# The first two experts' products and gather reordered on TensorE, the gate's products first, and two loads in smaller pieces, in a streamed mixture-of-experts block

### Which function is being tuned?

```python
def expert_ffn(xb, w_gu, b_gu, w_d, b_d):
    gu = xb @ w_gu + b_gu
    gate = jnp.minimum(gu[..., :EXPERT_FF], SWIGLU_LIMIT)
    up = jnp.clip(gu[..., EXPERT_FF:], -SWIGLU_LIMIT, SWIGLU_LIMIT)
    glu = gate * jax.nn.sigmoid(SWIGLU_ALPHA * gate)
    return ((up + 1.0) * glu) @ w_d + b_d

def reference(x, ...):
    h = rms_norm(x, g_attn_norm[l])
    x = x + token_mixer(h, ...)        # two attention branches, merged, w_o
    h = rms_norm(x, g_ffn_norm[l])
    x = x + moe_ffn(h, ...)            # top 4 of 32 experts, weighted sum of expert_ffn
    return rms_norm(x, g_final)
```

### Which lines change?

TensorE's program for the first four experts is written out ahead of the loop (the loop then begins at its second turn), and in it the back half of the first gather is done behind the second chunk of the first expert, and no longer ahead of the first. VectorE copies the turned routing weights ahead of its part of that gather. In the fourth chunk of every expert but the last, both gate products come ahead of both up products, and ScalarE copies the gate result as soon as it is full and then the up result, which VectorE copied before. Of the first expert of each pair, one of the four scatter products now stands between the two groups of transposes. The first half of the 17th load is issued in pieces of 256, 256 and 512 KB instead of two of 512 KB, and the last 512 KB of the last down rows in two pieces of 256 KB. In the last expert, ScalarE copies the front of the result when that is full.

```diff
-LAST_GU = ((0, 2, 4), (0, 2, 3, 4))
-LAST_ROWS = ((0, 2, 4), (0, 2, 3, 4))
+LAST_GU = ((0, 4, 8), (0, 4, 6, 8))
+LAST_ROWS = ((0, 4, 8), (0, 4, 6, 7, 8))
+IN_TURN = ((0, 0), (0, 1), (1, 0), (1, 1))
+GATES_FIRST = ((0, 0), (1, 0), (0, 1), (1, 1))
+PIECE_ENDS = ((0, 2, 4), (0, 1, 2, 4))
...
             if n in IN_PIECES:
-                for q in range(2):
-                    sp.wait_ge(piece_used[IN_PIECES.index(n)], q + 1)
-                    part = slice(SLOT // 4 * q, SLOT // 4 * (q + 1))
+                ends = PIECE_ENDS[IN_PIECES.index(n)]
+                for lo, hi in zip(ends, ends[1:]):
+                    sp.wait_ge(piece_used[IN_PIECES.index(n)], hi)
+                    part = slice(SLOT // 8 * lo, SLOT // 8 * hi)
...
+                    act.wait_ge(gate_full, n + 1)
+                    nc.scalar.activation(raw[:, 0, :], gate_bank, ACT.Copy).then_inc(raw_ready, 1)
                     if r == rounds - 1:
                         act.wait_ge(chunk_done, it * (UNROLL * PER_E) + (u * PER_E + 4))
...
-                    nc.scalar.activation(raw[:, 0, :], gate_bank, ACT.Copy).then_inc(raw_ready, 1)
+                    nc.scalar.activation(raw[:, 1, :], up_bank, ACT.Copy).then_inc(raw_up_ready, 1)
...
-                act.wait_ge(chunk_done, it * (UNROLL * PER_E) + UNROLL * PER_E)
+                act.wait_ge(last_front_full, 1)
...
-        take_gather(0)
         bank_full(dve, "wT")
         nc.vector.tensor_copy(pw[0:NE, :], bank[2][0:NE, 0:SEQ]).then_inc(read[2], 1)
         was_read(dve, "wT")
         dve.sem_inc(p_ready, 1)
+        take_gather(0)
...
-                    nc.vector.tensor_copy(raw[:, 1, :], up_bank).then_inc(raw_up_ready, 1)
...
         gather(0, 0)
-        gather(0, 1)
...
-                        for k in range(2):
-                            f = 2 * ch + k
-                            for j, b in ((0, gate_bank), (1, up_bank)):
+                        for k, j in GATES_FIRST if ch == 3 and not ending else IN_TURN:
+                            f, b = 2 * ch + k, (gate_bank, up_bank)[j]
...
+                            if f == KT - 1 and j == 0:
+                                ins.then_inc(last_gate_full if ending else gate_full, 1)
...
+                        if first and not redone and i == 0 and ch == 1:
+                            gather(0, 1)
...
                         ins.then_inc(turned, 1)
+                        if i % 2 == 0 and j == 0:
+                            scatter(it, i, 0, (0,))
...
                     if i % 2 == 0:
-                        scatter(it, i, 0)
+                        scatter(it, i, 0, (1,))
                         scatter(it, i, 1)
...
                             for c, lanes in halves:
+                                if r == 0 and of_last:
+                                    last_rows_here(half, j, c)
...
-                            if u == 0 and last and half == 0 and j < 2:
-                                ins.then_inc(piece_used[1], 1)
+                                if u == 0 and last and half == 0 and j < 2:
+                                    ins.then_inc(piece_used[1], 1)
...
+                            if half == 1 and j == 3 and c == 0:
+                                ins.then_inc(last_front_full, 1)
...
-            with pe.Fori(0, NE // UNROLL - 1) as it:
+            turn(0, False, True)
+            with pe.Fori(1, NE // UNROLL - 1) as it:
                 turn(it, False)
             turn(NE // UNROLL - 1, True)
```

More of the change, by code:

```diff
@@ L292, in build @@
     last_gu_here = [[sem(f"last_gu_here{h}{k}") for k in range(2 + h)] for h in range(2)]
-    last_down_here = [[sem(f"last_down_here{h}{k}") for k in range(2 + h)] for h in range(2)]
+    last_down_here = [[sem(f"last_down_here{h}{k}") for k in range(2 + 2 * h)] for h in range(2)]
+    last_front_full = sem("last_front_full")
     last_gate_full = sem("last_gate_full")
@@ L363, in build @@
     raw_up_ready = sem("raw_up_ready")
+    gate_full = sem("gate_full")
     turned = sem("turned")
@@ L617, in _ @@
             for k, (lo, hi) in enumerate(zip(ends, ends[1:])):
-                part = slice(SLOT // 4 * lo, SLOT // 4 * hi)
+                part = slice(SLOT // 8 * lo, SLOT // 8 * hi)
                 sp.dma_start(expert_slot(n % BODY)[:, part], src[:, part]).then_inc(here[k], 16)
@@ L1831, in experts, with scatter @@
             redone = rounds > 1
-            def scatter(it, i, t):
+            def scatter(it, i, t, parts=(0, 1)):
                 pe.wait_ge(y_ready, it * (2 * m) + (2 * i + 1))
@@ L1841, in scatter, with last_rows_here @@
                     pe.wait_ge(x_kept, 4)
-                for half in range(2):
+                for half in parts:
                     mm(bank[4 + 2 * t + half], pw[:, t * P:t * P + P],
                        ysb[:, half * 512:half * 512 + 512], False, False)
-            def last_rows_here(half, j):
-                if j in LAST_ROWS[half]:
-                    pe.wait_ge(last_down_here[half][LAST_ROWS[half].index(j)], 16)
+            def last_rows_here(half, j, c):
+                if 2 * j + c in LAST_ROWS[half]:
+                    pe.wait_ge(last_down_here[half][LAST_ROWS[half].index(2 * j + c)], 16)
             def spread_gain(row4, b):
@@ L1862, in experts, with turn @@
                 gather(1, 1)
-            def turn(it, final):
+            def turn(it, final, first=False):
                 for i, (u, r) in enumerate(body):
@@ L1886, in turn @@
                             expert_chunk_here(pe, it, u * PER_E + ch)
-                        for k in range(2):
-                            f = 2 * ch + k
-                            for j, b in ((0, gate_bank), (1, up_bank)):
[L1890 to L1897, removed]
+                        for k, j in GATES_FIRST if ch == 3 and not ending else IN_TURN:
+                            f, b = 2 * ch + k, (gate_bank, up_bank)[j]
+                            if r == 0 and of_last and ch >= 2 and 2 * (2 * k + j) in LAST_GU[ch - 2]:
+                                pe.wait_ge(last_gu_here[ch - 2][LAST_GU[ch - 2].index(2 * (2 * k + j))], 16)
+                            for c, lanes in halves:
+                                ins = mm(b[lanes, :].rearrange("p (q e) -> p q e", e=4), xg[:, f, own],
+                                         hidden(gate_up(u * PER_E + ch)[:, k, j * FF:(j + 1) * FF], c),
+                                         f == 0, f == KT - 1)
                                 if u == 0 and last and f == 0:
                                     ins.then_inc(piece_used[0], 1)
+                            if f == KT - 1 and j == 0:
+                                ins.then_inc(last_gate_full if ending else gate_full, 1)
                         if last:
@@ L1937, in turn @@
                         for j in range(4):
-                            if r == 0 and of_last:
-                                last_rows_here(half, j)
-                            elif r == 0 and j == 0:
+                            if r == 0 and not of_last and j == 0:
                                 if u * PER_E + 4 + half == IN_PIECES[1]:
-                                    pe.wait_ge(pieces_here[1], 32)
+                                    pe.wait_ge(pieces_here[1], 48)
                                 expert_chunk_here(pe, it, u * PER_E + 4 + half)
                             for c, lanes in halves:
+                                if r == 0 and of_last:
+                                    last_rows_here(half, j, c)
                                 ins = mm(out_bank[lanes, :], av[:, 2 * j + half, :],
@@ L1962, in last_expert @@
                             pe.wait_ge(last_av, 2 * half + j // 2 + 1)
-                        if r == 0:
-                            last_rows_here(half, j)
                         for c, lanes in halves:
+                            if r == 0:
+                                last_rows_here(half, j, c)
                             ins = mm(outs[c][lanes, :], av[:, 2 * j + half, :],
```

### Where does the old version spend its time?

One profiled execution on the slowest core, in us unless ns is written; L12 is line 12 of the kernel. 1 busy time (PEld: TensorE's weight loads), 2 busy tenths in 40 slices (PEclk: granted clock), 3 DMA queues, 4 the chain that ended last, 5 costly groups with the idle time before them and its releaser, 6 DMA issues.

```text
span 1090.2 us, 13362 instructions
## 1 busy us (share of the span) xinstructions
PE 1036.3 (95%) x5341; PEld 508.4 (47%) x5341; DVE 296.5 (27%) x576; ACT 249.3 (23%) x480; POOL 47.0 (4%) x95
## 2 busy tenths in 40 slices
PE   9999999999999999999999989898989898999997
PEld 7979997443434343434343434343433334343432
DVE  5677775221212121212111112121211011111213
ACT  5766665210111111101111111011101111111113
POOL 3062210000000000000000000000000000000000
PEclk9999999999999999999999999999999999999999
DMA  9942699999999999999999999999999999999995
GB/s 331 354 162 78 232 339 367 391 424 434 429 428 434 429 434 430 434 432 434 428 436 428 429 434 430 434 430 435 428 436 428 430 433 430 435 424 426 429 423 242
DMA packets 31160, 431.90 MB, mean 396 GB/s; under 512 B 3035, under 2 KB 4118, under 8 KB 15382
## 3 DMA queue, kind: packets, MB, share of 16 engines
q1 hardware_dynamic: 30816, 431.01, 93.8%
q0 software_dynamic: 240, 0.42, 0.2%
q10 hardware_dynamic: 70, 0.02, 0.0%
HBM read 430.39 MB, written 1.05 MB: 396 GB/s over the span
## 4 chain that ended last, share of the span: by engine, by line
PE 64%; DMA 31%; DVE 2%; ACT 1%; issue 1%; another core or an unknown queue 0%; SPq 0%; DVEq 0%; ACTq 0%
PE psum L1491 61%; DMA ring<-in_w_gu 31%; PE psum L1922 2%; ACT small L933 1%; PE psum L1667 0%; DMA x<-in_x 0%; PE psum L1909 0%; DVE small L1411 0%; DVE small L1412 0%; DVE small L1401 0%; DVE small L1406 0%; PE psum L1744 0%; DVE small L1408 0%; DVE ring L1447 0%
## 5 line engine op out<-in xcount | busy, mean ns | idle before, releaser
L1491 PE MATMUL psum<-ring,x 128*64 128x512 f32 x2048 | 462.1, 605 | 20.0 <-DMA ring<-in_w_gu 19.9
L1491 PEld LDWEIGHTS psum<-ring,x 128*64 128x64 f32 x2048 | 149.2, 139 | 314.2 <-issue 294.6
L1491 PE MATMUL psum<-ring,small 128*64 128x512 f32 (+1 forms) x1056 | 228.5, 586 | 0.7 <-DVE ring L1285 0.3
L1399 DVE COPY small<-psum 128x512 f32<-128x512 f32 x31 | 21.4, 691 | 470.1 <-PE psum L1491 470.1
L1491 PEld LDWEIGHTS psum<-ring,small 128*64 128x64 f32 (+1 forms) x1056 | 71.5, 136 | 144.3 <-issue 126.4
L933 ACT ACTIVATE small<-psum 128x512 f32<-128x512 f32 x31 | 18.5, 597 | 379.6 <-PE psum L1491 379.6
L944 ACT ACTIVATE x<-psum 64x512 f32<-64x512 f32 x62 | 36.6, 591 | 262.7 <-PE psum L1491 262.0
L1491 PE MATMUL psum<-h_hi,w 128*128 128x256 f32 x384 | 78.7, 295 | 0.0
L1491 PE MATMUL psum<-small,hn 128*128 128x128 f32 x512 | 62.9, 282 | 0.0
L1491 PEld LDWEIGHTS psum<-h_hi,w 128*128 128x128 f32 x384 | 61.9, 191 | 0.6 <-issue 0.2
L1491 PE MATMUL psum<-x,small 128*128 128x512 f32 x136 | 61.3, 593 | 0.9 <-DVE x L1443 0.9
(11 more groups left out here) (253 smaller groups left out, 675.2 us busy)
## 6 DMA issues: line engine op xcount, KB each, us to landing
ring<-in_w_gu SPq DMA_DIRECT2D x48, 4096.0 KB, 45.3
ring<-in_w_down SPq DMA_DIRECT2D x24, 4096.0 KB, 43.8
ring<-in_w_gu SPq DMA_DIRECT2D x28, 2048.0 KB, 31.6
ring<-in_w_down SPq DMA_DIRECT2D x13, 2048.0 KB, 15.0
ring<-in_w_in SPq DMA_DIRECT2D x6, 2048.0 KB, 16.9
ring<-in_w_gu SPq DMA_DIRECT2D x6, 1024.0 KB, 27.0
ring<-in_w_o SPq DMA_DIRECT2D x2, 2048.0 KB, 8.6
ring<-in_w_down SPq DMA_DIRECT2D x4, 1024.0 KB, 34.1
```

Of the source, the lines that this page charges most:

```text
L1399: nc.vector.tensor_copy(raw[:, 1, :], up_bank).then_inc(raw_up_ready, 1)
L1491: return nc.tensor.matmul(o, lhsT, rhs, start=start, stop=stop, skip_group_check=True)
```

### How fast was the old version?

| what | value |
|---|---|
| measured time, median (lowest to highest) | 1093.86 us (1093.71 to 1095.02) |
| time of the profiled execution, its span | 1092.03 us, 1090.2 us |
| TensorE busy / DMA engines' traffic | 95% of the span / 431.90 MB |
| granted clock of TensorE, mean | 0.99 |
| bandwidth between 300 and 400 us | 432 GB/s, DMA share 1.00 |
| first long wait of TensorE for weights in the chain | 581.71 us |

### Faster or slower?

The kernel needs nearly the same time, 0.32% more.

The changed kernel takes 1096.38 us (median of 9 runs, 1094.96 to 1097.95); the kernel before, in the same runs, 1093.64 us (1091.89 to 1095.02). The ratio is 1.0032, with a 95% interval of 1.0023 to 1.0040: slower by about 3.5 us by the ratio, 2.7 by the medians. The profiled execution of after took 1097.01 us with a span of 1095.1 us. It is a slower one of its kernel and that of before a faster one of its kernel, so between the two traces lie 4.9 us, more than the change costs; differences inside one stretch are the safer reading.

A forecast was written before the change was run, and what follows sets the result against it. The prediction took the weight stream as the bound from about 205 us on. Its terms, -0.75 + 1.4 + 0.8 = +1.4 us with 0 for the tail, stood behind a forecast of 1094.9 us, range 1092.2 to 1096.6.

The forecast's parts named there:

- no change: Whole kernel: time within 0.2% of the kernel before, chance 0.65; slower by over 0.2% had 0.18, faster 0.17.
- bound by the weight stream from about 205 us on: From about 205 us: DMA engines hold 432 GB/s, TensorE asks faster, so its savings in the loop only lengthen later waits.
- the first products start 0.75 us earlier: First expert's start: products need only the front gather half, start near 194.2 instead of 194.92; term -0.75 us.
- the third chunk comes some 2.1 us later: First expert: half gather and copy before the third chunk delay the 15th and 16th loads; dry queue, +1.4 us.
- the first down rows come some 1.8 us later: First expert's down rows: delayed although the earlier gate copy gives back 0.7 us; another +0.8 us of dry queue.
- the tail gains and loses nothing: Behind the last weights: finer down rows remove no wait, the earlier copy is hidden behind VectorE's; 0 us.
- The strongest other way: Around the first expert: deeper backlog makes the later third chunk free, earlier start fills dry stretches; 1091.5 us; faster by over 0.2% had 0.17.

### Why the sign was right, the size was half, and "no change" was the wrong call

The main cause of the slowdown is the move of the back half of the first gather behind the second chunk. With that move alone on the kernel before (the first turn written out and VectorE's order changed to match), the kernel took 1095.88 us against 1092.62, a ratio of 1.0034; with all of the change but that move, the written-out turn and VectorE's order still in it, 1092.79 us, a ratio of 1.0004. The move holds back the third chunk's products, the slots they free come later, and the queue of weights runs dry: between 208 and 209 us the DMA engines move 16 GB/s instead of 459, and from 195 to 230 us the stream leaves 5.8 us unused instead of 3.0 (5 us at 432 GB/s counted as full use of 5 us).

Point by point:

- That the kernel is bound by the weight stream from about 205 us on, so that TensorE's savings in the loop are worth nothing: right. Doing the gate products of the fourth chunk first took away 23.0 us of waits for ScalarE, and waits for weights grew from 19.9 to 34.5 us with no time gained. The reverse holds too: 42 more products of TensorE in six later turns (11.0 us busy) left the time as it was (a ratio of 1.0029 against 1.0032).
- That the first products start 0.75 us earlier, worth 0.75 us: right for the start, too much for its worth. They start 3.35 us behind the first gather's own start instead of 4.08; as that gather starts 0.24 us later in this trace, 0.49 us remain (194.43 against 194.92), and the stream from 195 to 205 us gains (327 - 288 + 353 - 351) x 5 / 432 = 0.47 us.
- That the third chunk comes some 2.1 us later and leaves a dry queue of 1.4 us: right in cause, and near in size partly by luck. The third chunk's products begin at 204.38, 2.5 us behind 194.92 + 13.95 / 2 = 201.9, and the stretches from 205 to 215 us lose 1.6 us against before. But the sum had the queue empty 4.9 us behind the issue of the 14th load at 201.3, at 206.2, until the 15th goes out at 207.6. In the trace the data last to about 208 (377 GB/s from 207 to 208), and the 15th load goes out at 208.08: there is hardly any time without a load issued. The loss is that of starting again: 16, 262 and 279 GB/s in the three microseconds from 208 on, 1.7 us against 432. The kernel with the gather move alone has 262, 213 and 115 GB/s from 207 on, with its load issued at 207.77, and loses 1.6 us there.
- That the first down rows come some 1.8 us later and that this costs 0.8 us: this is the step that failed. The delay is about right: 2.1 us (first products at 216.38 against 214.29), though by the prediction's own terms, 2.1 less the 0.7 that the earlier gate copy gives back, it would have been 1.4; the third chunk came 2.5 us later, and the copy gave back 0.5. The cost, a term that came without a working, is too small: the stretches from 215 to 230 us lose 13, 90 and 42 GB/s against before, (13 + 90 + 42) x 5 / 432 = 1.7 us, twice the forecast. The low rate stands where little is left to move: between 220.07 and 223.51 us no load is issued. Of the 6.3 MB issued since the queue was empty at 208 us, 5.0 MB had moved by 222 us and 5.3 by 223 us, so 1.3 and 1.0 MB are outstanding (an estimate from the GB/s of each microsecond), and 315 GB/s move. Why it is so low stays open. It is not the 256 KB pieces: with pieces of 512 KB the stretch from 220 to 225 us has 349 GB/s, while with the gather ahead and the 256 KB pieces it has 442. A short queue by itself is not enough either: the kernel with the gather move alone issues its loads at 220.28 and 223.71 us, has 1.2 and 0.7 MB outstanding by the same estimate, and moves 406 GB/s in that stretch. It loses 1.0 us from 215 to 230 and another 1.0 from 240 to 300 us, so the loss comes to about the same in the end (6.1 us unused against 5.8) but stands elsewhere.
- That the tail gains and loses nothing: right, 24.3 and 24.2 us from the last wait for weights to the end.
- The sum was -0.75 + 1.4 + 0.8 = +1.4 us, and with the terms as measured in this stretch it is -0.5 + 1.6 + 1.7 = +2.8 us. The 1094.9 us given lie only 1.0 us above the 1093.86 known of the kernel before, less than the sum itself, and no reason is given for the difference. The measured median, 1096.38 us, lies in the range of 1092.2 to 1096.6, but half the size was enough to call "within 0.2%" where the ratio is 1.0032.
- The strongest other way, a backlog deeper than the issue times suggest that swallows the delay: it did not happen. The backlog lasted some 1.8 us longer than the sum had it, to 208 instead of 206.2, and still ended as the next load went out.

The Trainium skill, "DMA: Bandwidth & Descriptors", section "Anatomy of one DMA — SWDGE (gpsimd) path", puts a fixed cost of some 2.0 us on every transfer, mostly for confirming that the last byte has landed. It is written for another issuing path than SyncE's, and no run here takes that cost apart. By such a cost alone, kernels that issue the same loads at the same distances would move the same. From 220 to 225 us the kernel with the gather move alone has 406 GB/s and the full change with pieces of 512 KB has 349, with the same loads 3.43 us apart (220.28 and 223.71, 219.88 and 223.31), so it does not explain the low rate there.

In these traces the DMA share is no measure of the stream: 0.97 goes with 340 GB/s from 220 to 225 us of the kernel after and with 406 GB/s from 215 to 220 us of the kernel before, and 1.00 with 315 GB/s from 223 to 224 us and with 431 GB/s from 300 to 400 us of the kernel after. The Trainium skill, "Perfetto Trace Analysis", section "Identifying the Most-Contended Engine", says to judge DMA by HBM utilization instead of occupancy; the trace agrees.

What else stays open: whether the gate-first order is worth a few tenths in the first expert. With all of the change but the gather move, first products to first down products take 18.87 us (195.80 to 214.67) instead of 19.37 (194.92 to 214.29), 0.5 us less, but the time does not show it within its interval.

### What carries over to other kernels?

In a kernel bound by a stream that refills slots as they are used, TensorE's time counts only while the ring is full, that is, until consumption has run ahead of the stream; there a delay between one slot used up and the next can cost time of the stream (here 2.5 us of delay cost 2.8 us), and later it is free (here 11.0 us of added products). So order the work there by when slots come free, not by when the first product can start: 0.5 us of earlier start was bought with third to sixth slots that came free 2.1 to 2.6 us later. When the room in the queue is counted, do not let it run to zero: a load issued just as the queue ran empty cost 1.6 to 1.7 us here before the stream was back at its rate. And give a term like the first down rows' a working and room in the range; its 0.8 us were 1.7.

### What did the runs show of the hardware that was not expected?

- The stream can fall below its rate before it is dry. These are two stretches of the kernel after, both with products running all the time:

```profile
222.00:223.00 1.00, 1.00 (x8) 0.42 (x6) 0.00 (x0) 0.00 (x0) 0.00 (x0) 1.00 0.97 315
223.00:224.00 1.00, 1.00 (x8) 0.30 (x6) 0.00 (x0) 0.49 (x1) 0.00 (x0) 1.00 1.00 315
```

  The DMA share is 0.97 and 1.00 at 315 GB/s; the kernel before moves 406 and 467 GB/s in the same two, and the kernel with the gather move alone 434 and 393. What makes the difference is not shown.
- An emptied queue costs more than the time in which it is empty: with the 15th load issued at 208.08 us, as the 14th drained, the microseconds from 208 on had 16, 262 and 279 GB/s, and only the fourth was back, with 475.
- 42 more products (84 matmul records, 11.0 us busy by themselves) in six later turns raised TensorE's total busy time by only 7.3 us; where the rest went is not shown.
